# First mixer's position transform from the sum and the difference of the two token tiles

## The chip, the cores and the metric

The kernel runs on one core of one Trainium2 chip. Time is device time in microseconds (us). The core has TensorE (matmuls), VectorE, ScalarE and GpSimd, SyncE, which issues most of the DMAs, and 16 DMA engines, which bring weights from HBM into the on-chip memory. In the profile they are PE (and PEld for its weight loads), DVE, ACT, POOL and SP. Each engine works through its own instructions in order and waits on semaphores for the others.

## The reference, cut to what matters

A trunk of two layers over 256 tokens of width 1024 (two token tiles of 128). Layer 0's mixer is half neighbourhood attention (8 heads), half Fourier mixing: for each of 8 channel groups of 64, the real part of a 2-D DFT over the 256 positions and the 64 channels. Behind each mixer stands a mixture of 32 experts, of which every token uses two.

```
def fourier_mix(u):                                   # u: (1, 256, 512)
    uf = u.reshape(B, S, FN_GROUPS, FN_GROUP_DIM)
    z = jnp.fft.fft2(uf, axes=(1, 3), norm='ortho').real
    return z.reshape(B, S, FN_WIDTH)

def even_mixer(xn, w_in, q_gain, k_gain, rel_bias, w_out):
    u = xn @ w_in
    q, k, v, ub = jnp.split(u, [512, 1024, 1536], axis=-1)
    q, k = rms_norm(heads(q), q_gain), rms_norm(heads(k), k_gain)
    a = neighbourhood_attention(q, k, heads(v), rel_bias)
    b = fourier_mix(ub)
    return jnp.concatenate([a, b], axis=-1) @ w_out

x = x + even_mixer(rms_norm(x, ev_norm), ...)         # layer 0
x = x + hier_moe(rms_norm(x, moe_norm[0]), ...)
x = x + odd_mixer(rms_norm(x, od_norm), ...)          # layer 1
x = x + hier_moe(rms_norm(x, moe_norm[1]), ...)
```

## The kernel before, in words

All engines' programs are written out by hand, one block for each engine, and semaphores tie them together. Memory is cut into eleven slots of 2 MB for weights. SyncE asks for the next expert piece as soon as its slot is free; slots that the first mixer uses for its own tiles come free only as that mixer ends.

The first mixer makes four blocks of 512 columns (q, k, v and the Fourier input) for both token tiles. The Fourier input of tile t is `u_block(t, 3)`: ScalarE writes tile 0's (line 787, semaphore `s_ua`), VectorE tile 1's (line 1234, `s_uv`).

The position transform is a product with cosines and sines at 129 frequencies, which makes 258 columns. `seq_dft(c)` (line 1831) does it for 128 channels at a time, c = 0 to 3, with one matmul for each token tile, both adding into one PSUM bank. ScalarE copies each result out (`copy_f1`, line 796); `channel_dft` (line 1843) then transforms over channels, pair by pair, and VectorE copies that out (`copy_f2`).

Beside it runs attention, a pipeline over heads h = 0 to 7: `scores` of two heads at a time (TensorE), `row_max(h)` (VectorE), `exp_scores(h)` (ScalarE; its first needs a table load of its own), `inv_sum(h)` (VectorE, line 1279), two scalings by the inverse sum (GpSimd, line 648), `probs_T(h)`, the transposes (TensorE, line 1879), `copy_probsT(h)` (ScalarE), `times_v(hp)` for two heads (TensorE), `copy_o(hp)` (VectorE). The projection `out_rows` fills TensorE in between. VectorE's order puts `copy_o(1)` ahead of `inv_sum(6)`, so that head 6's inverse sum waits for the products with v of heads 2 and 3.

Engine orders that the change touches: TensorE's list of calls (lines 1897 and on), ScalarE's list of copies and exponentials (809 and on), and GpSimd's program, which issues the loads of both layers' router weights and of the gate weights (lines 632 to 643) right after the bias mask (line 628), and then scales the eight heads (lines 645 to 649). The last thing it does for this mixer is to multiply the router weights by the norm's gains (line 654).

A matmul over float32 stands in the trace as two records, a transpose as one.

Of the kernel before, what the change touches and what calls it, by code (L numbers as in the profile page):

```python
# [19 lines left out]
P = 128  # L20
F32 = mybir.dt.float32
I32 = mybir.dt.int32
ALU = mybir.AluOpType
# [5 lines left out]
T = 256  # L29
TT = T // P  # L30
# [46 lines left out]
HALF = T // 2 + 1  # L77

C0_SEQ = 0
C0_CH = C0_SEQ + TT * 2 * HALF  # L80
C0_MASK = C0_CH + 3 * P
C0_SIZE = C0_MASK + GRID_W

# [7 lines left out]
def shape_constants():  # L91

    common = np.zeros((P, C_COMMON), np.float32)
    p = np.arange(P)
    common[:, C_IDENT:C_TRI] = np.eye(P)
    common[:, C_TRI:C_ONES] = p[:, None] < p[None, :]
    common[:, C_ONES:C_SLOTID] = 1.0
    common[:, C_SLOTID:C_RANKW] = np.arange(T + CAP)
    common[:, C_RANKW:C_THR] = (EXPERTS - np.arange(EXPERTS)) / (2 * EXPERTS)
    common[:, C_THR:C_COMMON] = CAP * np.arange(1, MAX_ROUNDS + 1) + 0.5  # L100

    l0 = np.zeros((P, C0_SIZE), np.float32)
    t = np.arange(T)
    ang = 2 * np.pi * ((t[:, None] * t[None, 0:HALF]) % T) / T
    norm = 1.0 / np.sqrt(T * 64)
    seq = np.concatenate([np.cos(ang), np.sin(ang)], axis=1) * norm
    l0[:, C0_SEQ:C0_CH] = seq.reshape(TT, P, 2 * HALF).transpose(1, 0, 2).reshape(P, -1)
    c = np.arange(64)
    ang = 2 * np.pi * ((c[:, None] * c[None, :]) % 64) / 64
    for j, m in enumerate((np.cos(ang), -np.sin(ang), np.sin(ang))):  # L110
        for g in range(2):
            o = C0_CH + j * P + 64 * g
            l0[64 * g:64 * g + 64, o:o + 64] = m
    qc = GRID_W - 1 - p % GRID_W
    lo = np.clip(qc - NA_WIN // 2, 0, GRID_W - NA_WIN)
    kc = np.arange(GRID_W)
    ok = (kc[None, :] >= lo[:, None]) & (kc[None, :] < lo[:, None] + NA_WIN)
    l0[:, C0_MASK:C0_SIZE] = np.where(ok, 0.0, NEG)

    l1 = np.zeros((P, C1_SIZE), np.float32)  # L120
    s, tt = p[:, None], t[None, :]
    fw0 = np.where(tt >= s, 0.0, NEG)
    bw1 = np.where(tt <= s + P, 0.0, NEG)
    bw0 = np.where(tt[:, :P] <= s, 0.0, NEG)
    fw1 = np.where(tt[:, :P] >= s, 0.0, NEG)
    l1[:, C1_MASK:C1_SEL] = np.concatenate([fw0, bw1, bw0, fw1], axis=1)
    for h in range(HEADS):
        l1[h % 4 * 32 + h, C1_SEL + h * P:C1_SEL + (h + 1) * P] = 1.0
    return common, l0, l1
# [7 lines left out]
def build(nc, a, out):  # L137
    ctx = ExitStack()
    with ctx:
# [3 lines left out]
        def sem(name):  # L143
            return ctx.enter_context(nc.semaphore(name))
# [145 lines left out]
        s_qn = sem("qk_normed")  # L290
        s_qTp = {"A": sem("qkT_in_psum_A")}
        s_qT = {"A": sem("qkT_copied_A")}
        s_f1 = sem("seq_dft_done")
        s_f1c = sem("seq_dft_copied")
        s_f2 = sem("ch_dft_done")
# [106 lines left out]
        XS = [A["mixT"][:, k * DC // 2 * P:(k + 1) * DC // 2 * P].rearrange("p (c n) -> p c n", c=DC // 2) for k in range(4)]  # L402
        r1_low = A["PT1"]
        AB = A["AB"].rearrange("p (c n) -> p c n", c=4)
        seqdft = A["lcst"][:, C0_SEQ:C0_CH].rearrange("p (t n) -> p t n", t=TT)
        chdft = A["lcst"][:, C0_CH:C0_MASK].rearrange("p (j n) -> p j n", j=3)
        namask = A["lcst"][:, C0_MASK:C0_SIZE]

# [196 lines left out]
        @block.gpsimd  # L605
        def _(pool):
            def bcast(row, n):
                return row.rearrange("(o n) -> o n", o=1).broadcast_to([P, n])

            pool.wait_ge(s_load["x"], 16)  # L610
            pool.wait_ge(s_load["x_low"], 16)
            for t in range(TT):
                pool.tensor_copy(x3[:, t].rearrange("p (c q) -> p c q", c=DC),
                                 x_in[:, t].rearrange("p (q c) -> p c q", c=DC)).then_inc(s_xd, 1)
            pool.wait_ge(*arrived["A", 3])
            for r in range(2):
                for k in range(BIAS_ROWS):


                    base = (k + 5 - r) * REL_C + (REL_C // 2 - (GRID_W - 1))  # L620
                    src = bass.AP(tensor=a["ev_rel_bias"].tensor, offset=base,
                                  ap=[[1, GRID_W], [REL_SIZE, HEADS], [1, GRID_W]])
                    pool.dma_start(bias_a[GRID_W * r:GRID_W * (r + 1), k], src).then_inc(s_load["bias"], 16)

            pool.wait_ge(s_load["bias"], 16 * 2 * BIAS_ROWS)
            pool.wait_ge(s_load["lc0"], 16)
            every = A["bias"].rearrange("p (n k) -> p n k", k=GRID_W)
            pool.tensor_tensor(every, every, namask.unsqueeze(1).broadcast_to([P, BIAS_ROWS * HEADS, GRID_W]),
                               ALU.add).then_inc(s_biasm, 1)
            route = w_route[:, 0:2 * DC * ROUTE].rearrange("p (l c n) -> p l c n", l=2, c=DC)  # L630
            pool.memset(w_route[:, 2 * DC * ROUTE:], 0.0).then_inc(s_rw, 1)
            for l in range(2):
                pool.dma_start(route[:, l, :, 0:GROUPS],
                               a["moe_w_rg"][l].rearrange("(p c) n -> p c n", p=P)).then_inc(s_load["route"], 16)
                pool.dma_start(route[:, l, :, GROUPS:ROUTE],
                               a["moe_w_re"][l].rearrange("(p c) n -> p c n", p=P)).then_inc(s_load["route"], 16)
                pool.dma_start(b_route[:, l * ROUTE:l * ROUTE + GROUPS],
                               bcast(a["moe_b_rg"][l], GROUPS)).then_inc(s_load["route"], 16)
                pool.dma_start(b_route[:, l * ROUTE + GROUPS:(l + 1) * ROUTE],
                               bcast(a["moe_b_re"][l], EXPERTS)).then_inc(s_load["route"], 16)  # L640
            pool.dma_start(w_gates[:, :].rearrange("p (c n) -> p c n", c=DC),
                           a["od_w_in"][0, :, 3072:3104].rearrange("(p c) n -> p c n", p=P)).then_inc(s_load["gates"], 16)
            pool.dma_start(b_gates[:, :], bcast(a["od_gate_bias"][0], 32)).then_inc(s_load["gates"], 16)

            for h in range(HEADS):
                pool.wait_ge(s_rl, h + 1)
                for t in range(TT):
                    pool.tensor_scalar(P_a[:, h % 4, t], P_a[:, h % 4, t],  # L648
                                       A["st"][:, 64 + 2 * h + t:65 + 2 * h + t], None, ALU.mult).then_inc(s_pn, 1)

            pool.wait_ge(s_load["route"], 128)
            pool.wait_ge(s_load["gmoe"], 32)
            each = w_route[:, 0:2 * DC * ROUTE].rearrange("p (k n) -> p k n", n=ROUTE)
            pool.tensor_tensor(each, each, g_dealt[:, 0:2 * DC].unsqueeze(2).broadcast_to([P, 2 * DC, ROUTE]),
                               ALU.mult).then_inc(s_rw, 1)

            pool.wait_ge(used["B"], PIECES)
            pool.dma_start(C["lcst"], a["c_layer1"]).then_inc(s_load["lc1"], 16)  # L658
            pool.wait_ge(s_pp, 10)
            pool.wait_ge(s_ts, 7)  # L660
            pool.tensor_tensor(w_g1[:, lo], w_g1[:, hi], w_g1[:, lo], ALU.subtract).then_inc(s_cg, 1)
            pool.wait_ge(*arrived["C", 5])
            pool.wait_ge(s_pp, 11)
            pool.tensor_tensor(TC3, w_v1[:, hi], w_v1[:, lo], ALU.subtract).then_inc(s_cg, 1)
            pool.wait_ge(*arrived["C", 4])
            pool.wait_ge(s_cg, 2)
            pool.tensor_tensor(w_v1[:, lo], TC3, w_v0[:, lo], ALU.add).then_inc(s_cg, 1)
            pool.wait_ge(s_pp, 15)
            pool.wait_ge(s_ts, 8)
            pool.tensor_tensor(w_v1[:, lo], w_v1[:, hi], w_v1[:, lo], ALU.subtract).then_inc(s_cg, 1)  # L670
# [3 lines left out]
        def _(act):  # L674
# [133 lines left out]

            copy_f1(0)
            copy_f1(1)  # L810
            exp_scores(0)
            copy_f1(2)
            exp_scores(1)
            copy_f1(3)
            exp_scores(2)
            copy_probsT(0)
            exp_scores(3)
# [700 lines left out]
        def _(pe):  # L1518
# [312 lines left out]
            def seq_dft(c):  # L1831

                if c == 0:
                    pe.wait_ge(s_ua["A"], 3)
                    pe.wait_ge(s_uv["A"], 4)
                    pe.wait_ge(s_load["lc0"], 16)
                elif c >= 2:
                    pe.wait_ge(s_f1c, c - 1)
                for t in range(TT):
                    last = mm(mbank(6 + c % 2)[:, 0:2 * HALF], vf_a[:, t, 512 + c * P:512 + (c + 1) * P], seqdft[:, t, :], t == 0, t == 1)  # L1840
                last.then_inc(s_f1, 1)

            def channel_dft(c):
# [57 lines left out]
            seq_dft(2)  # L1901
            seq_dft(3)
            scores(2)
            probs_T(0)
            channel_dft(0)
            channel_dft(1)
            probs_T(1)
            scores(3)
            channel_dft(2)
# [233 lines left out]
```

## Time and profile before

| | |
|---|---|
| median of 3 runs | 1137.54 us (1137.46 to 1137.73) |
| the profiled execution's own time | 1137.76 us |
| its span, first to last instruction | 1135.4 us |
| busy: TensorE matmuls | 848.2 us (75%) |
| busy: VectorE, ScalarE, GpSimd | 268.0, 167.4, 60.8 us (24%, 15%, 5%) |
| DMA moved | 439.27 MB, mean 387 GB/s |
| chain that ended last, by engine | DMA 54%, TensorE 39%, VectorE 3% |

The span runs from the first to the last instruction; the execution's own time is 2.4 us longer. A share of busy time is an average over stages with different limits, so the stage around the change is read by itself: the first mixer, up to about 113 us. A bracket at the end of a timeline row gives the idle time of the engine just before it, and what ended it.

### The profile page before, as it was taken

To read this page: it belongs to the slowest core of one execution; us is meant where nothing else is said; L and a number is where in the kernel's file an instruction comes from. 1 tells how busy PE (TensorE), PEld (TensorE's weight loads), DVE (VectorE), ACT (ScalarE), POOL (GpSimd) and SP (SyncE) were. 2 spreads that over 40 slices of the span, in tenths; PEclk is the share of its full clock that TensorE was granted. 3 is DMA by queue.
4 is the path that set the end of the run, shared out by engine and by line. 5 is a ranking of instruction groups with operands and counts; after the bars stand their busy time and mean duration, and the time that the engine had idled before them with its cause. 6 is when DMAs were issued, how large, how long until landed. Compare 5 with 4: busy or idle time off the path is not lost.

```text
span 1135.4 us, 20340 instructions
## 1 busy us (share of the span) xinstructions
PE 848.2 (75%) x9129; PEld 505.5 (45%) x9129; DVE 268.0 (24%) x810; ACT 167.4 (15%) x457; POOL 60.8 (5%) x52
## 2 busy tenths in 40 slices
PE   9999996656586756566799999956666674656566
PEld 4454663434343434334574556634343442434243
DVE  3651521011002111101267635211110020111111
ACT  2141210001011000101223232101010010101011
POOL 1561000000000000000005000000000000000000
PEclk9999997878779787878999999998887798888888
DMA  9994999999999999999990668999999999999996
GB/s 340 340 338 180 384 423 428 425 429 427 425 428 426 427 427 428 426 427 428 397 361 12 250 287 357 428 427 427 427 427 427 426 426 428 427 427 427 427 427 281
DMA packets 46870, 439.27 MB, mean 387 GB/s; under 512 B 4736, under 2 KB 5984, under 8 KB 21952
## 3 DMA queue, kind: packets, MB, share of 16 engines
q1 hardware_dynamic: 44240, 433.96, 91.7%
q0 software_dynamic: 1088, 2.97, 1.3%
q8 instruction: 72, 1.18, 0.4%
q10 hardware_dynamic: 1456, 1.04, 0.3%
q14 instruction: 14, 0.11, 0.0%
HBM read 436.91 MB, written 1.05 MB: 386 GB/s over the span
## 4 chain that ended last, share of the span: by engine, by line
DMA 54%; PE 39%; DVE 3%; SPq 1%; ACT 1%; issue 1%; POOL 0%; DVEq 0%; ACTq 0%
DMA mem<-in_moe_w_up 45%; PE psum L1520 29%; DMA mem<-in_moe_w_down 7%; PE psum L1796 6%; PE psum L1684 2%; DMA mem<-in_ev_w_in 2%; PE psum L1676 1%; PE psum L1699 1%; SPq L508 0%; PE psum L1537 0%; DVE mem L1081 0%; ACT mem L732 0%; DVE mem L1273 0%; DVE mem L1269 0%; SPq L483 0%
## 5 line engine op out<-in xcount | busy, mean ns | idle before, releaser
L1520 PE MATMUL psum<-mem 128*32 128x256 f32 (+5 forms) x6984 | 582.7, 429 | 264.4 <-DMA mem<-in_moe_w_up 228.1
L1520 PEld LDWEIGHTS psum<-mem 128*32 128x32 f32 (+2 forms) x6984 | 319.7, 130 | 500.4 <-issue 398.9
L1129 DVE TENSOR_TENSOR mem<-psum,mem 128x128 f32<-128x128 f32 x62 | 18.1, 292 | 640.9 <-ACT mem L746 622.4
L746 ACT ACTIVATE mem<-psum 128x128 f32<-128x128 f32 x62 | 17.2, 278 | 511.1 <-PE psum L1520 511.1
L1684 PE MATMUL psum<-mem 32*128 32x256 f32 x1024 | 73.3, 400 | 3.0 <-ACT mem L752 2.0
L1796 PE MATMUL psum<-mem 128*128 128x512 f32 x168 | 74.8, 597 | 0.1
L1520 PE MATMUL psum<-mem,x 128*128 128x128 f32 (+1 forms) x512 | 63.7, 284 | 7.2 <-DVE mem L1081 3.7
L1520 PEld LDWEIGHTS psum<-mem,x 128*128 128x128 f32 x512 | 62.0, 202 | 8.8 <-DVE mem L1081 4.5
L1684 PEld LDWEIGHTS psum<-mem 32*128 32x128 f32 x1024 | 46.2, 184 | 30.7 <-issue 23.4
L1796 PEld LDWEIGHTS psum<-mem 128*128 128x128 f32 x168 | 31.0, 190 | 38.7 <-issue 37.8
L1089 DVE TENSOR_SCALAR mem<-cst,mem 128x128 f32<-128x128 f32 x124 | 37.2, 342 | 20.5 <-PE psum L1676 20.4
L752 ACT COPY mem<-psum 128x256 f32<-128x256 f32 x62 | 23.1, 372 | 100.9 <-PE psum L1520 100.9
L748 ACT COPY mem<-psum 128x256 f32<-128x256 f32 x62 | 23.1, 373 | 66.3 <-PE psum L1676 66.2
L1676 PE MATMUL psum<-cst,mem 128*128 128x128 f32 x128 | 28.5, 305 | 3.3 <-ACT mem L732 3.3
L722 ACT ACTIVATE mem<-psum,g_dealt 128x128 f32<-128x128 f32 x64 | 18.3, 368 | 61.9 <-PE psum L1520 52.3
L1130 DVE STREAM_TRANSPOSE mem<-mem 128x128 f32<-128x128 f32 x62 | 25.1, 405 | 2.1
L1081 DVE TENSOR_SCALAR mem<-cst,mem,small 128x32 f32<-128x32 f32 x108 | 23.5, 294 | 7.4 <-PE psum L1684 7.4
L658 POOL DMA_DIRECT2D mem<-in_c_layer x1 | 0.6, 596 | 460.4 <-PE psum L1520 460.4
L1676 PEld LDWEIGHTS psum<-cst,mem 128*128 128x128 f32 x128 | 13.0, 142 | 24.0 <-issue 20.5
L1096 DVE TENSOR_SCALAR mem<-psum,g_dealt 128x128 f32<-128x128 f32 x64 | 18.0, 344 | 19.4 <-PE psum L1520 17.5
L648 POOL TENSOR_SCALAR mem<-mem 128x256 f32<-128x256 f32 x16 | 14.6, 923 | 14.7 <-DVE mem L1279 14.6
L1424 DVE SCALAR_TENSOR_TENSOR mem<-psum,mem 128x256 f32<-128x256 f32 (+1 forms) x32 | 11.1, 410 | 2.4 <-PE psum L1520 1.5
(213 smaller groups left out, 368.2 us busy)
## 6 DMA issues: line engine op xcount, KB each, us to landing
mem<-in_moe_w_gate SPq DMA_DIRECT2D x64, 2048.0 KB, 47.5
mem<-in_moe_w_up SPq DMA_DIRECT2D x64, 2048.0 KB, 48.1
mem<-in_moe_w_down SPq DMA_DIRECT2D x60, 2048.0 KB, 43.1
mem<-in_od_w_in SPq DMA_DIRECT2D x6, 2048.0 KB, 21.7
mem<-in_ev_w_in SPq DMA_DIRECT2D x3, 2048.0 KB, 19.1
mem<-in_moe_w_down SPq DMA_DIRECT2D x6, 1024.0 KB, 6.8
mem<-in_ev_w_out SPq DMA_DIRECT2D x2, 2048.0 KB, 25.5
mem<-in_od_w_out SPq DMA_DIRECT2D x2, 2048.0 KB, 21.1
```

The source lines that it names most:

```text
L722: nc.scalar.activation(xT_m[:, c], bank(6)[:, c * P:(c + 1) * P], ACT.Copy, scale=g_moe[l][:, c:c + 1]).then_inc(s["xT_a"], 1)
L748: nc.scalar.copy(M["GT"], bank(6)[:, 0:T]).then_inc(s["gtc"], 1)
L752: nc.scalar.copy(M["y"], bank(5)[:, 0:COLS]).then_inc(s["y"], 1)
L1081: ins = V.tensor_scalar(Ss_m[:, t, k], slotid[:, 0:CAP], rk3[:, t, e:e + 1], inv_rms(t), ALU.is_equal, ALU.mult)
L1089: V.tensor_scalar(Gs_m[:, t], slotid[:, 0:CAP].unsqueeze(1).broadcast_to([P, QUAD, CAP]), rk3[:, t, e:e + 1], G3[:, t, e:e + 1], ALU.is_eq ...
L1096: V.tensor_scalar(xT_m[:, c], bank(7)[:, c % 4 * P:(c % 4 + 1) * P], g_moe[l][:, c:c + 1], None, ALU.mult).then_inc(s["xT_v"], 1)
L1129: link(V.tensor_tensor(M["h"], src, M["sg"], ALU.mult))
L1130: V.transpose(hT_m, h_m).then_inc(done, 1)
L1520: return nc.tensor.matmul(out_, lhsT, rhs, start=start, stop=stop)
L1676: last = nc.tensor.transpose(bank(6)[:, t * P:(t + 1) * P], M["Gs"][:, t * P:(t + 1) * P], ident)
L1684: last = nc.tensor.matmul(bank(g)[:, t * COLS:(t + 1) * COLS], M["GT"][g * CAP:(g + 1) * CAP, t * P:(t + 1) * P], M["y"][g * CAP:(g + 1) * ...
L1796: last = nc.tensor.matmul(bank(b_), xs[:, c, :], w[:, c, :], start=first and c == 0, stop=True, skip_group_check=True)
```

## The change

Frequency f of the position transform multiplies token p + 128 by the factor (-1)^f of what it multiplies token p by. So even frequencies can be taken from the sum of the two token tiles and odd ones from their difference, over 128 positions instead of 256. GpSimd forms sum and difference in two tiles that are free at that time. Each `seq_dft(c)` stays at two matmuls, now of 130 and 128 columns, each complete in itself, written to every second column of the same PSUM bank. The constant table loses 258 of its columns.

To free GpSimd for the two additions, the router loads of layer 1 and the gate loads move to a place behind the wait for head 6's inverse sum. ScalarE's second pair of copies each move one place ahead, and on TensorE the transposes of head 0 move behind the first two channel transforms.

```
-    ang = 2 * np.pi * ((t[:, None] * t[None, 0:HALF]) % T) / T
+    ang = 2 * np.pi * ((p[:, None] * t[None, 0:HALF]) % T) / T
...
+    parts = [f(ang[:, k::2]) for k in range(2) for f in (np.cos, np.sin)]
...
+        u_sum, u_diff = A["PT1"], A["PT0"]
...
-            for l in range(2):
+            def route_loads(l):
...                                       (its four loads are unchanged)
-            pool.dma_start(w_gates[:, :].rearrange("p (c n) -> p c n", c=DC),
-                           a["od_w_in"][0, :, 3072:3104].rearrange("(p c) n -> p c n", p=P)).then_inc(s_load["gates"], 16)
-            pool.dma_start(b_gates[:, :], bcast(a["od_gate_bias"][0], 32)).then_inc(s_load["gates"], 16)
+            route_loads(0)
+            pool.wait_ge(s_ua["A"], 3)
+            pool.wait_ge(s_uv["A"], 4)
+            pool.tensor_tensor(u_sum, u_block(0, 3), u_block(1, 3), ALU.add).then_inc(s_ud, 1)
+            pool.tensor_tensor(u_diff, u_block(0, 3), u_block(1, 3), ALU.subtract).then_inc(s_ud, 1)
             for h in range(HEADS):
                 pool.wait_ge(s_rl, h + 1)
+                if h == 6:
+                    route_loads(1)
+                    pool.dma_start(w_gates[:, :].rearrange("p (c n) -> p c n", c=DC),
+                                   a["od_w_in"][0, :, 3072:3104].rearrange("(p c) n -> p c n", p=P)).then_inc(s_load["gates"], 16)
+                    pool.dma_start(b_gates[:, :], bcast(a["od_gate_bias"][0], 32)).then_inc(s_load["gates"], 16)
                 for t in range(TT):
                     pool.tensor_scalar(P_a[:, h % 4, t], P_a[:, h % 4, t],
...
             copy_f1(0)
             copy_f1(1)
+            copy_f1(2)
             exp_scores(0)
-            copy_f1(2)
+            copy_f1(3)
             exp_scores(1)
-            copy_f1(3)
             exp_scores(2)
...
                 if c == 0:
-                    pe.wait_ge(s_ua["A"], 3)
-                    pe.wait_ge(s_uv["A"], 4)
+                    pe.wait_ge(s_ud, 2)
                     pe.wait_ge(s_load["lc0"], 16)
                 elif c >= 2:
                     pe.wait_ge(s_f1c, c - 1)
-                for t in range(TT):
-                    last = mm(mbank(6 + c % 2)[:, 0:2 * HALF], vf_a[:, t, 512 + c * P:512 + (c + 1) * P], seqdft[:, t, :], t == 0, t == 1)
+                both = mbank(6 + c % 2)[:, 0:2 * HALF].rearrange("p (j f) -> p j f", j=2)
+                mm(both[:, :, 0::2], u_sum[:, c * P:(c + 1) * P],
+                   seqdft[:, 0:2 * EVEN].rearrange("p (j f) -> p j f", j=2))
+                last = mm(both[:, :, 1::2], u_diff[:, c * P:(c + 1) * P],
+                          seqdft[:, 2 * EVEN:2 * HALF].rearrange("p (j f) -> p j f", j=2))
                 last.then_inc(s_f1, 1)
...
             scores(2)
-            probs_T(0)
             channel_dft(0)
             channel_dft(1)
+            probs_T(0)
             probs_T(1)
```

## Rows read from the trace of the kernel before

**Rows 1.** The page's 40 slices of the span: busy tenths of the DMA engines.
```profile
DMA  9994999999999999999990668999999999999996
```

**Rows 2.** Chain that ended last: start us, us, engine, what it writes, line.
```profile
52.06 10.30 PE psum L1796 x24
...
65.41 0.38 ACT mem L799
65.80 1.28 ACT L792
...
68.38 0.66 DVE mem L1269 x2
...
74.69 0.70 DVE mem L1273
75.74 1.83 POOL mem L648 x2
77.62 0.66 PE psum L1879 x4
...
97.39 14.95 PE psum L1520 x40
...
158.52 32.48 DMA mem<-in_moe_w_up
```

**Rows 3.** Busy time by stretch: us, engines' busy us (instructions), TensorE clock, DMA share, GB/s.
```profile
62.30:78.20 15.90, 14.09 (x97) 10.93 (x96) 12.85 (x36) 10.39 (x32) 8.20 (x10) 1.00 0.96 333
78.20:113.00 34.80, 34.80 (x119) 16.24 (x119) 6.51 (x18) 7.21 (x18) 8.40 (x9) 1.00 0.57 226
```

**Rows 4.** Timeline of SyncE: start us, us, queue, line, the load that is issued.
```profile
104.05 0.33 SPq L490 DMA_DIRECT2D mem<-in_moe_w_up  x1
...
128.44 0.33 SPq L500 DMA_DIRECT2D mem<-in_moe_w_down  x1
```

**Rows 5.** Groups by form, 46 to 113 us: operands, count, busy us, mean ns, idle before.
```profile
L1520 PE MATMUL psum<-mem 128*128 128x258 f32 x16 | 4.0, 393 | 0.0
```

**Rows 6.** Line 1607, matmuls into scattered PSUM columns: ns shortest/median/longest, first and last start.
```profile
L1607 PE MATMUL psum<-x,cst x8: 379/379/379, 120.3 to 694.7; 128*128 128x256 f32 x8
```

**Rows 7.** Timeline of all engines, 61.8 to 72 us: start, us, engine, line, instruction, [idle before].
```profile
63.36 1.61 PEld L1520 LDWEIGHTS psum<-mem 128*128 128x128 f32 x8 [0.33 <-issue]
...
64.53 0.38 ACT L799 COPY mem<-psum 128x258 f32<-128x258 f32 x1 [13.49 <-PE psum L1520]
...
66.36 1.61 PEld L1520 LDWEIGHTS psum<-mem 128*128 128x128 f32 x8 [0.33 <-issue]
...
68.22 0.17 DVE L1279 RECIPROCAL mem<-mem 128x2 f32<-128x2 f32 x1 [1.38 <-ACT mem L792]
...
70.38 0.66 PE L1879 MATMUL psum<-cst,mem 128*128 128x128 f32 x4 [0.94 <-POOL mem L648]
```

**Rows 8.** Timelines of VectorE and GpSimd: the last Fourier input, a two-input operation of GpSimd.
```profile
58.97 0.75 DVE L1229 SCALAR_TENSOR_TENSOR mem<-psum,small,mem 128x512 f32<-128x512 f32 x1 [2.58 <-PE psum L1796]
...
92.47 1.16 POOL L654 TENSOR_TENSOR w_route<-w_route,g_dealt 128x576 f32<-128x576 f32 x1
```

**Rows 9.** Timeline of GpSimd: first and last of six loads that move.
```profile
58.92 0.90 POOL L633 DMA_DIRECT2D w_route<-in_moe_w_rg  x1
...
62.67 0.55 POOL L643 DMA_DIRECT2D b_gates<-in_od_gate_bias  x1
```

**Rows 10.** Timelines of GpSimd and TensorE: scalings of heads 6 and 7, head 6's transposes.
```profile
88.88 3.63 POOL L648 TENSOR_SCALAR mem<-mem 128x256 f32<-128x256 f32 x4 [6.24 <-DVE mem L1279]
...
91.71 0.60 PE L1879 MATMUL psum<-cst,mem 128*128 128x128 f32 x4
```

**Rows 11.** TensorE's timeline after two pauses; then one stretch as in rows 3.
```profile
205.77 3.66 PE L1520 MATMUL psum<-mem 128*32 128x256 f32 x64 [2.37 <-issue]
...
176.45 5.89 PE L1520 MATMUL psum<-mem 128*32 128x256 f32 x64 [4.47 <-DMA mem<-in_moe_w_up]
...
176.50:181.00 4.50, 4.50 (x44) 2.41 (x48) 0.00 (x0) 0.00 (x0) 0.00 (x0) 0.50 1.02 433
```

More of the change, by code:

```diff
@@ L79 @@
 C0_SEQ = 0
-C0_CH = C0_SEQ + TT * 2 * HALF
+EVEN, ODD = HALF // 2 + 1, HALF // 2
+C0_CH = C0_SEQ + 2 * HALF
 C0_MASK = C0_CH + 3 * P
@@ L103, in shape_constants @@
     t = np.arange(T)
-    ang = 2 * np.pi * ((t[:, None] * t[None, 0:HALF]) % T) / T
+    ang = 2 * np.pi * ((p[:, None] * t[None, 0:HALF]) % T) / T
     norm = 1.0 / np.sqrt(T * 64)
-    seq = np.concatenate([np.cos(ang), np.sin(ang)], axis=1) * norm
-    l0[:, C0_SEQ:C0_CH] = seq.reshape(TT, P, 2 * HALF).transpose(1, 0, 2).reshape(P, -1)
+    parts = [f(ang[:, k::2]) for k in range(2) for f in (np.cos, np.sin)]
+    l0[:, C0_SEQ:C0_CH] = np.concatenate(parts, axis=1) * norm
     c = np.arange(64)
@@ L292, in build @@
         s_qT = {"A": sem("qkT_copied_A")}
+        s_ud = sem("u_tiles_combined")
         s_f1 = sem("seq_dft_done")
@@ L404, in build @@
         AB = A["AB"].rearrange("p (c n) -> p c n", c=4)
-        seqdft = A["lcst"][:, C0_SEQ:C0_CH].rearrange("p (t n) -> p t n", t=TT)
+        seqdft = A["lcst"][:, C0_SEQ:C0_CH]
+        u_sum, u_diff = A["PT1"], A["PT0"]
         chdft = A["lcst"][:, C0_CH:C0_MASK].rearrange("p (j n) -> p j n", j=3)
```

## Prediction

> **What bounds the kernel now.** I read the slices first, then the chain of waits in order of time, then the first mixer engine by engine. The slices show the 16 DMA engines at 9 tenths nearly throughout, with a hole in the fourth slice, 85 to 114 us [rows 1]: two layers of expert weights bound the kernel, and the first mixer is one of the places where the stream stops. In the chain [rows 2] the reader is to see two regimes ahead of the first weight wait at 158.52. Up to 77.62 the chain changes engine: a sequence transform's copy on ScalarE, a table load, exponentials, VectorE's row maxima, GpSimd's scaling, then a transpose. From there on it is TensorE without a break. The stretches agree [rows 3]: TensorE is busy 14.09 of 15.90 us between 62.3 and 78.2, and 34.80 of 34.80 from there to 113.0, while DMA's share falls to 0.57. SyncE's issues say how the mixer's end reaches the kernel's end [rows 4]: the next weights are asked for at 104.05, and the half slot after which the stream no longer pauses at 128.44, both released by work behind the mixer. So a microsecond won or lost in the mixer is a microsecond at the end, one for one. Each part is therefore asked only: what does it do to TensorE's last matmul of the mixer?
>
> **The halved transforms.** Sixteen matmul records of 258 columns become sixteen of 130 or 128 [rows 5]. The dense products run 24 records of 512 columns in 10.30 us, 0.838 ns a column [rows 2]; 258 columns are 0.216 us, 129 are 0.108. Two chunks are 8 records, so each pair loses 0.86 us, both pairs 1.73 us of TensorE. The new outputs go to every second PSUM column. The trace has one scattered write, at line 1607 with a step of 8, and its 256-column records take 379 ns [rows 6], no more than others, so I charge nothing; 0.4 us is the upper end (a quarter more on 1.73 us).
>
> **GpSimd's sum and difference.** They need the last of the two VectorE sums, 58.97 + 0.75 = 59.72 [rows 8]. By then GpSimd has issued layer 0's four route loads and, the four of layer 1 being gone, is idle at 58.92 [rows 9]. Its two additions over 512 columns are not in the trace; its product over 576 columns took 1.16 us [rows 8], so they cost between 1.03 (in proportion) and 1.16 us each. The difference is ready at about 62.0. TensorE comes to it only after the first scores, at 63.36 [rows 7]. Cost nothing, hidden by the scores and the dense product ahead of them; the cover is 1.3 us, so it would show from 1.7 us an addition on. The range is 0 to 1 us, and I take 0. Behind the waiting instruction on GpSimd stands the first scaling, which is not due until 68 us.
>
> **ScalarE's order.** Copy 2 now stands ahead of the first exponential. The table load belongs to that exponential and starts the moment copy 1 ends, 65.80 [rows 2]; VectorE then idles 1.38 us for it until 68.22 [rows 7]. When is copy 2 ready? Copy 0 started 1.17 us after its weights, at 64.53; chunk 2's weights come 3.00 us after chunk 0's [rows 7]. That gives 67.53 before, less 0.86 for the pair ahead and 0.43 for its own half: 66.24. With 0.38 us for the copy the load starts at 66.63, not 65.80: **0.83 us later**. Earlier transforms don't help, because the copy put ahead waits for the third of them. From 68.38 to 74.69 + 0.70 the chain is VectorE's row maxima of heads 2 to 5 with the small copies and sums between them [rows 2], and VectorE is busy 12.85 of the 15.90 us [rows 3], so 0.83 reaches GpSimd's scaling at 75.74 and the transpose at 77.62. Moving the first channel transforms ahead of the first transpose fills TensorE's 0.94 us gap there [rows 7], but TensorE is not what ends this stretch; its gaps only grow. Bounds: if the load slipped into the wait ahead of copy 2, it would run from copy 1's new end, 65.79 - 0.86 = 64.93, to 66.21, and the exponential start at 66.63, 0.46 us earlier than now; so -0.46 to +0.83. I take +0.83, since the load's row follows the copy ahead and is named with the exponential's line.
>
> **The loads moved into head 6.** Six issues on GpSimd's own queue (four route, two gate) ran back to back from 58.92 to 62.67 + 0.55, 4.30 us [rows 9], under cover of an idle engine. Now they stand behind the wait for head 6's inverse sum and ahead of its two scalings. That wait ended at 88.88, released by VectorE's reciprocal; four scalings took 3.63 us, so head 6's pair was ready at 90.70, and TensorE took its transpose at 91.71, with 1.0 us to spare [rows 10]. The 6.24 us of idleness in front of that row are no cover: they lie ahead of the wait, the issues behind it. With 4.30 us put in, the pair is ready at 88.88 + 4.30 + 1.82 = 95.00, and with the 0.05 us from scalings to transpose in the chain (75.74 + 1.83 to 77.62) [rows 2] TensorE starts at 95.05 instead of 91.71: **3.34 us of stall**. Queued behind this transpose are the products with v, the output rows and head 7's transpose, nothing that can go ahead; head 7's pair follows at 96.8, and TensorE, which now goes on from that transpose at 97.39 [rows 2], wants it some 3 us later than now. What the loads bring is wanted only by line 654 and by the stages behind the mixer. Bounds: no stall if the issues leave the arithmetic free, 3.34 if they hold it for their length; I take 3.34, since in these rows each issue begins when the one before it ends.
>
> **What a stall does to the clock.** TensorE ran at 2.4 GHz through the mixer. A 2.37 us pause before 205.77 left the clock alone; a 4.47 us pause before 176.45 was followed by 4.5 us at 0.50 of it, 1.2 GHz [rows 11]. A stall of 3.34 us lies between them. Half of 4.5 us is 2.25 us more, if it falls. The Trainium skill, "TensorE: Matmul & The Clock Gate", section "Why this matters for your kernels", advises against idle gaps between matmul bursts as they return the engine to the low rate; by that rule the sum would be the first rival's, and the trace agrees for its longer pause only.
>
> **Sum.** 0 + 0 + 0.83 + 3.34 = 4.17 us on the profiled execution's 1137.76 gives 1141.93; that execution is 0.22 above the median, so 1141.7 for the median.
>
> **Rivals.** (1) *The clock falls in the stall.* +2.25 us, 1144.0. For: the 4.47 us pause; against: the 2.37 us pause. (2) *The softmax doesn't move late.* The table load overlaps the wait, -0.46 in place of +0.83, with the stall kept: 1140.4. Against it stands the load's row directly behind the copy. (3) *The issues don't hold the scalings.* Then only +0.83 is left: 1138.4. The Trainium skill, "GPSIMD Engine Reference", section "When to use GPSIMD", says that a pair of the engine's cores makes the descriptors of such loads, which would leave the others free. No row of this trace has arithmetic beside an issue. (4) *Faster: the stretch to 78 belongs to TensorE after all.* The transforms' 1.73 and the filled gap's 0.94 would then come off, 2.67 us, and this wins as long as the stall is shorter than that, that is if the issues hold GpSimd for under 1.0 + 2.67 = 3.7 us of the 4.30; with no hold, 1134.9. Against: TensorE's two gaps in that stretch are there because GpSimd was late, and the chain names other engines. (5) *The additions are late* by up to 1 us past their cover: 1142.7.
>
> **How the numbers follow.** Forecast 0.42, clock 0.32, softmax not late 0.10, issues free 0.08, faster 0.04, late additions 0.04. The difference from no change is measurable from 0.2%, 2.3 us, that is outside 1135.3 to 1139.8. The forecast, the clock, the late additions and most of the second rival lie above: 0.85 slower; issues free and the rest 0.11 same; 0.04 faster. The range runs from 1139.4, which takes in the second rival (1140.4) with 1 us of spread, to 1145.0, a clock that stays low 2 us longer than in the row: it holds 0.85 or so.
>
> **What would show it.** In the profile after: transform records of 128 and 130 columns and half the time; ScalarE with three copies in a row, the table load at about 66.6; the transpose of head 3 about 0.8 us later than 77.62; six issues on GpSimd at about 89.7, and in front of head 6's transpose a TensorE gap of over 3 us that ends on GpSimd; the first issue of 104.05 at about 108.2. I am wrong if GpSimd's scalings run beside its issues, if that gap is under 1 us, or if the mixer's end and the kernel's end move by different amounts.

## The result, and the profile after

The changed kernel takes 1143.84 us (median of 5 runs, 1142.87 to 1144.25) against 1137.54: a ratio of 1.0052, 95% interval 1.0042 to 1.0062. It is slower, as forecast. It is 2.1 us slower than the 1141.7 forecast and 0.2 us from the first rival, in which the clock falls in the stall (1144.0). The execution that was profiled took 1143.06 us.

The chain of waits of the changed kernel (columns as in [rows 2]; lines are those of the changed kernel, 11 further down on ScalarE and GpSimd, 13 at the transposes):

```profile
65.75 0.37 ACT mem L810
66.14 1.28 ACT L803
67.44 1.10 ACT mem L803 x4
...
76.06 1.83 POOL mem L659 x2
77.90 0.04 issue
77.94 0.66 PE psum L1892 x4
...
88.62 0.42 DVE mem L1294
...
89.41 0.96 POOL w_route L637
...
93.24 0.54 POOL b_gates L657
...
93.81 1.83 POOL mem L659 x2
95.64 0.04 issue
95.69 1.11 PE psum L1892 x4
96.80 5.63 PE psum L1531 x16
```

Before, the chain never left TensorE after 77.62 [rows 2]. Now it leaves it once more, at 88.62: VectorE's copy, the reciprocals, and then six load issues, one behind the other, ahead of two scalings. The table load stands behind the third copy. GpSimd's timeline shows the same from its side (start, us, engine, line, operation, idle before it):

```profile
59.36 1.26 POOL L649 TENSOR_TENSOR mem<-mem 128x512 f32<-128x512 f32 x1 [1.84 <-DVE mem L1240]
60.58 1.26 POOL L650 TENSOR_TENSOR mem<-mem 128x512 f32<-128x512 f32 x1
...
89.41 0.96 POOL L637 DMA_DIRECT2D w_route<-in_moe_w_rg  x1 [6.71 <-DVE mem L1290]
...
93.23 0.55 POOL L657 DMA_DIRECT2D b_gates<-in_od_gate_bias  x1
93.81 3.62 POOL L659 TENSOR_SCALAR mem<-mem 128x256 f32<-128x256 f32 x4
```

The 6.71 us of idleness end with the wait; the issues come after them, and the scalings after the issues. TensorE's timeline, and three stretches with the columns of [rows 3], show what that costs:

```profile
95.69 1.11 PE L1892 MATMUL psum<-cst,mem 128*128 128x128 f32 x4 [3.48 <-POOL mem L659]
96.73 5.70 PE L1531 MATMUL psum<-mem 128*64 128x256 f32 x16
102.26 0.60 PE L1892 MATMUL psum<-cst,mem 128*128 128x128 f32 x4
```

```profile
92.00:96.00 4.00, 0.52 (x3) 0.32 (x3) 0.00 (x0) 0.00 (x0) 3.97 (x6) 0.93 0.45 73
96.00:99.00 3.00, 3.00 (x13) 1.53 (x12) 0.25 (x1) 0.58 (x1) 2.54 (x3) 0.53 0.00 0
99.00:102.50 3.50, 3.50 (x11) 1.54 (x11) 0.18 (x1) 0.00 (x0) 0.00 (x0) 1.00 0.00 0
```

TensorE pauses 3.48 us in front of head 6's transposes, and from 96 to 99 it has 0.53 of its clock, 1.2 GHz for nearly all of it. Head 6's four transposes take 1.11 us where they took 0.60 [rows 10]. SyncE's first issue behind the mixer moves from 104.05 to 109.53, the half slot from 128.44 to 133.91 [rows 4]:

```profile
109.53 0.33 SPq L493 DMA_DIRECT2D mem<-in_moe_w_up  x1
...
133.91 0.33 SPq L503 DMA_DIRECT2D mem<-in_moe_w_down  x1
```

**A measure inside the trace.** Executions of the kernel before lie between 1136.4 and 1139.1 us, which is wide for terms of 1 us. So the experiments are also read by one stretch of each trace: from the first scores to the start of the projection's last run of 40 matmul records. Before it takes 34.93 us (62.30 to 97.23, the start on TensorE's timeline), after it 40.92 (61.78 to 102.70). The difference of 5.99 has three parts, by the starts of the transposes of heads 3, 6 and 7: up to head 3 16.16 us against 15.32, +0.84; from head 3 to head 6 17.75 against 14.09, +3.66; from head 6 to head 7 6.57 against 5.08, +1.49.

### The profile page after: what moved, and what is told of

The parts are those of the page before. It is cut to its first block, busy times and chain, and to the rows that moved or that the text cites. A ratio compares the mean times of both kernels' runs of the same rounds, so it can differ in the third digit from the quotient of the medians.

```text
span 1141.3 us, 20343 instructions
## 1 busy us (share of the span) xinstructions
PE 852.4 (75%) x9129; PEld 508.0 (45%) x9129; DVE 268.0 (23%) x810; ACT 167.3 (15%) x457; POOL 62.3 (5%) x54
## 4 chain that ended last, share of the span: by engine, by line
DMA 52%; PE 42%; DVE 2%; ACT 1%; SPq 1%; issue 1%; POOL 1%; DVEq 0%
DMA mem<-in_moe_w_up 44%; PE psum L1531 31%; DMA mem<-in_moe_w_down 7%; PE psum L1807 6%; PE psum L1695 2%; PE psum L1687 1%; PE psum L1710 1%; DMA mem<-in_ev_w_in 0%; SPq L511 0%; PE psum L1548 0%; POOL mem L659 0%; DVE mem L1092 0%; PE psum L1892 0%; ACT mem L743 0%; DVE mem L1284 0%
```

## Experiments

The theory: the loss is the issues' place (a stall of some 3.5 us), the clock that falls behind the stall, and the late table load.

**The issues ahead of the wait.** Only their place against one wait differs from the changed kernel.

```
             for h in range(HEADS):
-                pool.wait_ge(s_rl, h + 1)
                 if h == 6:
                     route_loads(1)
                     ...
+                pool.wait_ge(s_rl, h + 1)
                 for t in range(TT):
```

> The changed kernel with head 6's six load issues ahead of the wait for head 6's inverse sum instead of behind it; nothing else. Theory (the issues hold GpSimd's scalings, and the clock falls only because of that stall): the issues run right behind head 5's scalings, about 82.8 to 87.2 us, inside 6.7 us in which GpSimd idled; TensorE's gap of 3.49 us in front of head 6's transposes goes, the clock stays at 2.4 GHz through the mixer, and only the late table load is left: about 1138.4 us. Rival 1 (the clock's cost has another cause): only 3.5 us come off, 1140.4. Rival 2 (the loads cost where they land, not where they are issued): 1143 to 1144, unchanged.

Measured: 1137.58 us, ratio to the kernel before 0.9999 (0.9990 to 1.0008), stretch 35.79 us (62.05 to 97.84). GpSimd and then TensorE in its trace:

```profile
82.92 0.96 POOL L637 DMA_DIRECT2D w_route<-in_moe_w_rg  x1
...
86.75 0.55 POOL L656 DMA_DIRECT2D b_gates<-in_od_gate_bias  x1
89.50 3.62 POOL L659 TENSOR_SCALAR mem<-mem 128x256 f32<-128x256 f32 x4 [2.20 <-DVE mem L1290]
```

```profile
92.32 0.60 PE L1892 MATMUL psum<-cst,mem 128*128 128x128 f32 x4
97.40 0.60 PE L1892 MATMUL psum<-cst,mem 128*128 128x128 f32 x4
```

The same six issues run under GpSimd's idleness; 2.20 us of it are even left. The stall and the slow clock are gone, and with them the whole loss of 6.3 us in time, 5.13 us of it in the stretch. Both rivals fall. What stays in the stretch is +0.86, the softmax's delay.

**The moved loads alone**, in the kernel before:

```
-            for l in range(2):
+            def route_loads(l):
...                                       (its four loads are unchanged)
-            (the two gate loads)
+            route_loads(0)
             for h in range(HEADS):
                 pool.wait_ge(s_rl, h + 1)
+                if h == 6:
+                    route_loads(1)
+                    (the two gate loads)
```

> The kernel before with one part of the change: the six loads moved behind head 6's wait; transforms, copies and transposes as before. Theory: the stall comes with the loads alone, a gap of 3.3 to 3.5 us in front of head 6's transposes; 1137.5 + 3.4 = 1141 without a fall of the clock, up to 1143.2 with one. Rival (the halved transforms, the scattered outputs or the additions bring part of the loss, and the loads less than 2 us): under 1139.5.

Measured: 1142.95 us, ratio 1.0045 (1.0031 to 1.0059), stretch 40.29 us. TensorE:

```profile
95.14 0.66 PE L1884 MATMUL psum<-cst,mem 128*128 128x128 f32 x4 [3.49 <-POOL mem L653]
95.72 6.36 PE L1525 MATMUL psum<-mem 128*64 128x256 f32 x16
101.92 0.60 PE L1884 MATMUL psum<-cst,mem 128*128 128x128 f32 x4
```

Without any halved transform the pause is the same 3.49 us and head 7 follows 6.78 us behind head 6. The transforms have no part in the pause or in the slow clock behind it.

**The stall filled.** Four matmuls into a bank that nobody reads keep TensorE busy while it waits:

```
             out_rows(1, 0, fourier)
+            pe.wait_ge(s_load["cst"], 16)
+            for _ in range(4):
+                mm(mbank(7), ident, cst[:, 0:512])
             probs_T(6)
```

> The changed kernel with four matmuls of 512 columns (8 records, 3.4 us) into a bank that nobody reads, in front of head 6's transposes: TensorE works through the stall and is not late for it. Theory (part of the loss is the clock that falls in the stall): the transposes start when they do now, the clock stays at 2.4 GHz, head 7's transposes follow 5.1 us later as in the kernel before instead of 6.6, and the time falls by 1.5 to 2.3 us, 1141.5 to 1142.3. Rival (the clock is not the cause of the 1.5 us; the work behind the stall is late for another reason): 1143.5 or more.

Measured: 1140.92 us, ratio 1.0030 (1.0018 to 1.0041), stretch 39.50 us.

```profile
91.84 3.60 PE L1531 MATMUL psum<-cst 128*128 128x512 f32 x8
95.49 0.66 PE L1892 MATMUL psum<-cst,mem 128*128 128x128 f32 x4
96.08 4.72 PE L1531 MATMUL psum<-mem 128*64 128x256 f32 x16
100.63 0.60 PE L1892 MATMUL psum<-cst,mem 128*128 128x128 f32 x4
```

Head 6's transposes are no earlier, but head 7's follow after 5.14 us. Useless work makes the kernel 2.9 us faster by the medians, 2.5 by the ratios, whose intervals don't meet (1.0042 to 1.0062 without it); that is more than the forecast 1.5 to 2.3 and than the 1.4 us by which the stretch is shorter than in the traced execution of the changed kernel. Of the 2.67 us between the two traced executions (1143.06 and 1140.39) 1.63 are there when SyncE issues the half slot (133.91 and 132.28); the rest comes behind the mixer, and its cause is open. What the filling shows is the 1.4 us: the second part of the loss is the clock.

**How often the clock falls.** Two more traces of the changed kernel and one of the moved loads alone:

> The changed kernel again, for a second trace. In its first trace the stall delayed head 6's transposes by 3.66 us and the clock that fell behind it cost 1.49 us (head 7's transposes 6.57 us behind head 6's, against 5.08 before), which explains 1143.06 us, that execution's own time, but not the executions at 1143.8 to 1144.3. Theory (the clock stays low longer in those): the delay of 3.66 us is the same in every trace, and the distance from head 6's to head 7's transposes varies with the execution's time, 6.5 to 8.5 us. Rival (the rest of the loss lies elsewhere): that distance is 6.6 us also where the execution takes 1143.8 or more.

> The changed kernel, a third trace. Theory (clock): the distance from head 6's to head 7's transposes is 6.5 to 8.5 us and goes with the execution's time. Rival (elsewhere): 6.6 us whatever the time.

> The kernel before with the moved loads alone, a second trace; its executions took 1141.4 to 1143.8 us, the traced one 1141.86 with 6.78 us from head 6's to head 7's transposes. Theory: the pause is 3.5 us again, and an execution of 1143 or more has a distance of over 7.5 us. Rival: the distance is 6.8 us whatever the time.

Measured: 1142.85, 1141.58 and 1142.49 us, with 6.78, 5.14 and 6.78 us from head 6 to head 7. The second of them:

```profile
95.64 0.66 PE L1892 MATMUL psum<-cst,mem 128*128 128x128 f32 x4 [3.49 <-POOL mem L659]
...
100.78 0.60 PE L1892 MATMUL psum<-cst,mem 128*128 128x128 f32 x4
```

```profile
96.00:99.00 3.00, 3.00 (x15) 1.41 (x14) 0.42 (x1) 0.59 (x1) 2.50 (x3) 1.00 0.00 0
```

The same pause, and the clock stays at 2.4 GHz: this execution took 1141.58 us, the forecast's own case. In five of the six traces with a pause of 3.48 or 3.49 us (the sixth is of the kernel with ScalarE's order back, below) the clock fell, for 1.49 to 1.71 us of loss. In four of these five it fell only after TensorE had gone on, as in the second trace of the changed kernel (columns as in [rows 3]):

```profile
95.73:96.70 0.97, 0.97 (x8) 0.73 (x10) 0.00 (x0) 0.28 (x1) 0.97 (x2) 1.00 0.01 1
97.00:100.00 3.00, 3.00 (x9) 1.21 (x6) 0.42 (x1) 0.00 (x1) 1.59 (x2) 0.50 0.00 0
```

The theory's longer distances, up to 8.5 us, were in no trace, and a constant 6.6 is refuted too. The executions of the changed kernel at 1143.8 and above have no trace; what they lose beyond this stays open.

**A shorter stall.** The gate loads ahead of the wait, the four route loads behind it:

```
             for h in range(HEADS):
+                if h == 6:
+                    (the two gate loads)
                 pool.wait_ge(s_rl, h + 1)
                 if h == 6:
                     route_loads(1)
-                    (the two gate loads)
```

> The changed kernel with the two gate loads ahead of head 6's wait and only the four route loads behind it (0.96 + 0.89 + 0.56 + 0.55 = 2.96 us in its trace). Theory (the stall is the issues' length less 1.0 us, and a pause of 2 us leaves the clock alone): a gap of 2.0 to 2.1 us, the clock at 2.4 GHz, head 7's transposes 5.1 us behind head 6's; the stretch of 34.93 us grows to 37.7 to 37.9; about 1140.4. Rival (any stall brings the clock down): head 7's transposes 6.3 to 6.8 us behind; 1141.6 to 1142.2.

Measured: 1140.14 us, ratio 1.0025 (1.0016 to 1.0034), stretch 39.58 us in the traced execution of 1141.36 us.

```profile
94.21 0.85 PE L1893 MATMUL psum<-cst,mem 128*128 128x128 f32 x4 [1.98 <-POOL mem L660]
95.00 6.11 PE L1532 MATMUL psum<-mem 128*64 128x256 f32 x16
100.94 0.60 PE L1893 MATMUL psum<-cst,mem 128*128 128x128 f32 x4
```

The stall is the issues' length less 1 us again. But in the trace a pause of 1.98 us was followed by the slow clock (6.73 us to head 7), as the rival had it and where a theory built on [rows 11] had none. The median, 1140.14, is the theory's. The eleven executions form two groups, seven at 1139.6 to 1140.3 and four at 1141.4 to 1141.8, and the traced one is of the upper. That the upper group is the one with the fall is a reading; one trace shows it.

**ScalarE's order back** to that of before, in the changed kernel:

```
-            copy_f1(2)
             exp_scores(0)
-            copy_f1(3)
+            copy_f1(2)
             exp_scores(1)
+            copy_f1(3)
```

> The changed kernel with ScalarE's copies in the order of before (copy 2 behind the first exponentials, copy 3 behind the second). Theory (copy 2 ahead of the table load delays the softmax): the load starts with the end of copy 1, about 1.2 us earlier than now, the first exponentials about 0.85 to 1.2 us earlier, head 3's transpose moves by as much, and the time falls by 0.9 to 1.3 us, 1142.5 to 1142.9. Rival (the additions on GpSimd or TensorE's own order set the stretch to 78 us): unchanged within 0.3 us, 1143.5 to 1144.1.

Measured: 1143.57 us, ratio 1.0051 (1.0038 to 1.0065), stretch 40.19 us. In time that is no change that can be told: the median is the rival's, and the executions lie between 1141.5 and 1144.6. In the trace (ScalarE, VectorE, TensorE):

```profile
64.25 1.28 ACT L803 ACT_TABLE_LOAD   x1
...
70.80 0.75 DVE L1280 TENSOR_TENSOR mem<-psum,mem 128x256 f32<-128x256 f32 x2 [0.66 <-PE psum L1892]
...
76.82 0.66 PE L1892 MATMUL psum<-cst,mem 128*128 128x128 f32 x4 [1.64 <-POOL mem L659]
```

The table load starts right behind copy 1, and from the first scores (61.60) to head 3's transposes it is 15.22 us, 0.94 less than in the changed kernel. That confirms the late table load at about the predicted size. VectorE now waits 0.66 us for head 0's transposes, which the change had put behind the channel transforms.

**The halved transforms alone**: issues ahead of the wait, and both orders as before.

> The halved transforms alone: the changed kernel with the six issues ahead of head 6's wait, ScalarE's copies and TensorE's transposes of head 0 in the order of before. From the first scores to the start of the projection's last run of 40 records the kernel before takes 34.93 us (62.30 to 97.23). Theory (the reorderings give the gain of the halved transforms away; with only ScalarE's order undone VectorE still waited 0.66 us for head 0's transpose): this stretch falls to 33.8 to 34.2 us, 0.7 to 1.1 less than before; about 1136.7, in time hardly to be told from before. Rival (the halved transforms bring nothing, since the softmax is bound by VectorE alone): 34.8 to 35.0 us.

> The halved transforms alone, a second trace. The first had the clock fall at 69.57 us, 2.0 us behind the start of a pause of 1.50 us, and the first channel transforms ran at 1.2 GHz (3.59 us for 16 records against 1.95): a stretch of 35.34 us. Theory (the fall hides the gain, and most executions don't have it): without a fall the stretch is 33.7 to 34.2 us, with one 35.3. Rival (the halved transforms alone gain nothing in this order): 34.8 us or more without a fall.

Measured: 1136.08 us, ratio 0.9987 (0.9978 to 0.9996). The first trace and the second, TensorE, and of the second ScalarE's table load:

```profile
69.05 0.66 PE L1892 MATMUL psum<-cst,mem 128*128 128x128 f32 x4 [1.50 <-POOL mem L659]
69.54 3.59 PE L1531 MATMUL psum<-mem 128*128 128x129 f32 x16
```

```profile
61.87 4.38 PE L1531 MATMUL psum<-mem 64*128 64x256 f32 x32
...
69.10 0.65 PE L1892 MATMUL psum<-cst,mem 128*128 128x128 f32 x4 [1.50 <-POOL mem L659]
69.59 1.95 PE L1531 MATMUL psum<-mem 128*128 128x129 f32 x16
...
64.52 1.28 ACT L803 ACT_TABLE_LOAD   x1
```

In both TensorE pauses 1.50 us, longer than the 0.94 of [rows 7], since its transforms end earlier. In the first trace the clock fell behind that pause, the channel transforms took 3.59 us, and the stretch was 35.34. In the second it did not fall: 1.95 us, and a stretch of 34.09 us (to 95.96), 0.84 less than before. So transforms forecast to be 1.73 us shorter bring 0.84 us of time, and the longer pause can take it back. The table load, which stands behind copy 1, starts 2.65 us after the first scores instead of 3.50 [rows 2]: what comes through is the first pair of chunks alone, 0.86 us by the forecast.

**The table load early**, with the halved transforms alone and with the kernel before:

```
             nc.scalar.activation(u_block(0, 3), bank(0), ACT.Copy, ...).then_inc(s_ua["A"], 1)
+            act.wait_ge(s_load["cst"], 16)
+            nc.scalar.activation(small[:, 82:83], ones[:, 0:1], ACT.Exp)
```

> The same, and a one-column exponential on ScalarE right after the copy of tile 0's Fourier input, so that the table load runs in its 13 us of idleness. Theory (the table load is on the path behind copy 1): VectorE's idle time in front of the first inverse sum goes, and the stretch of before's 34.93 us falls by a further 0.4 to 0.6, to 33.3 to 33.7; about 1136.2. Rival (TensorE or GpSimd is next): no shorter than with the halved transforms alone.

> The kernel before with that one-column exponential and nothing else. Theory: VectorE idles 1.38 us for the first exponentials there; with the table in place the first of them starts at the end of copy 1 or of head 0's row maximum, about 65.8 instead of 67.09; the stretch of 34.93 us falls by 0.9 to 1.4, to 33.5 to 34.0, without any change to the transforms; about 1136.4. Rival (the longer transforms hold TensorE, which then sets the stretch): less than 0.5 us.

Measured: 1135.19 us, ratio 0.9980 (0.9971 to 0.9989), stretch 33.45 us (61.62 to 95.07); in the kernel before 1136.36 us, 0.9992 (0.9983 to 1.0001, which takes in no change), stretch 33.92 us (62.35 to 96.27). ScalarE and then TensorE of the first:

```profile
50.38 1.28 ACT L800 ACT_TABLE_LOAD   x1
51.67 0.20 ACT L800 ACTIVATE small<-cst 128x1 f32<-128x1 f32 x1
63.43 0.82 ACT L812 COPY mem<-psum 128x258 f32<-128x258 f32 x2 [11.55 <-PE psum L1533]
64.61 0.51 ACT L805 ACTIVATE mem<-mem 128x256 f32<-128x256 f32 x1 [0.36 <-DVE mem L1287]
```

```profile
68.20 0.66 PE L1894 MATMUL psum<-cst,mem 128*128 128x128 f32 x4 [0.86 <-POOL mem L659]
```

The load runs in ScalarE's idleness at 50 us. One extra instruction of one column takes 1.01 us off the stretch of the kernel before, more than the halved transforms do by themselves (0.84). With the table early the halved transforms add 0.47 us (33.92 to 33.45). This version is faster than both kernels, by 2.4 us than the one before; 1.48 us of that are in the stretch, and the rest is taken up in the last section.

## Why the prediction was right, and where it was off

- *What bounds the kernel; one for one.* Right. The stretch grew by 5.99 us, the issues behind the mixer by 5.5 in the trace's time, in a trace whose first scores start 0.52 us earlier. The kernel's end follows: the span grew by 5.9 us and the execution by 5.30. In all fourteen traces the span ends 1005.9 to 1007.4 us after the half slot is issued, whatever the kernel; that scatter of some 1.5 us behind the mixer is what a single execution can't resolve.
- *The halved transforms, outputs to every second column at no cost.* Right. From the first scores to the third, with all four transforms between, TensorE worked 6.01 us before (62.29 to 68.30) and 4.38 after: 1.63 us less, where 1.73 was forecast. The groups by form have 8 records of 130 columns at 302 ns and 8 of 128 at 274, against 393 for 258 [rows 5]; the channel transforms' 129 columns to adjacent places take 288. It is also right that none of it reaches the path in the changed kernel's order; in the order of before 0.84 us does.
- *GpSimd's additions.* Hidden, as said. Their size was too small: 1.26 us each instead of 1.03 to 1.16; ready at 61.84, wanted at 62.84, so 1.0 us of cover was left where 1.3 had been reckoned. (By the prediction's own rows the cover would have held up to 1.8 us an addition, not 1.7: 59.72 to 63.36 is 3.64.)
- *ScalarE's order.* Right: +0.83 predicted; head 3's transposes come 0.84 later in the changed kernel, and 0.94 earlier with ScalarE's order undone. With the issues' place undone, +0.86 is all that is left. In the execution's time it is not seen; the last section has a reason for it that is not shown.
- *The loads moved into head 6.* Right in the mechanism; 3.34 predicted, 3.66 measured. Of the 0.32, 0.2 us lie between the reciprocal's start and the first issue (88.96 to 89.41, against 0.25 us to a scaling before: 88.63 to 88.88), and 0.1 in the issues (89.41 to 93.81 is 4.40, not 4.30). The rival by which the issues leave the arithmetic free is refuted by the two experiments that move only them.
- *What a stall does to the clock.* This is where the prediction was off, in the chance and not in the mechanism. I put a fall at 0.32 against 0.42 for none, because 3.34 us lies between a pause that left the clock alone and one that did not [rows 11]. Five of six traces with that pause have the fall, and the measured median belongs to this rival. The reading was wrong in kind: I took the pause's length alone for what decides. Of the six falls behind these two stalls of 3.5 and 2 us, one came in the pause (3.23 us from its start) and five after it had ended, up to 1.5 us after; pauses of 1.98 and 1.50 us were followed by one, while 2.37 us [rows 11] and, in the other trace of the same kernel, 1.50 us were not. So behind a pause of this size the clock falls in some executions of a kernel and not in others, and what decides it is open. The price was near: 2.25 us predicted from half of 4.5 us, 1.49 to 1.71 in the traces. That the median lies within 0.2 us of this rival's 1144.0 is in part luck: the three parts come to 6.0 to 6.2 us, the last section's 0.9 comes off them, and some 1 us of the 6.3 has no trace. The Trainium skill, "TensorE: Matmul & The Clock Gate", section "Why this matters for your kernels", advises against idle gaps between bursts of matmuls. Five of the six traces with the 3.5 us pause agree, and so does the filled stall; one kept its clock. The advice is for long gaps, so the shorter pause of [rows 11] doesn't speak against it, as the prediction has it.
- *Faster, if the issues held GpSimd for under 3.7 us of the 4.30.* They held it for 4.40. Of the 2.67 us 0.84 come off, and only in the order of before; the rest of the stretch to 78 did not belong to TensorE.

## What to carry to other kernels

Idle time shown in front of a row ends with that row's wait: work put behind the wait is on the path, but for what was to spare there (1.0 us here), and work put ahead of it is free as long as it fits (4.40 of 6.71 us here). Here one line's place was worth 6.3 us in 1138, and in time all of the loss. Count every issue of a moved load as time on the engine that issues it, and the clock after the stall as part of the stall's price. A halved piece of work pays only where something on the path waits for it; here a table load moved into idleness paid more than the halving.

## What was not expected

Useless matmuls in a stall made the kernel faster, and a pause of 1.50 us was followed by the slow clock in one execution and not in the next.

In the ten traces of kernels with the smaller constant table the execution's own time is 1.76 to 1.85 us longer than its span (1143.06 and 1141.3 for the changed kernel), in the four with the full table 2.29 to 2.36 (1137.76 and 1135.4 before). All executions whose span is on record agree: 1.74 to 1.85 us against 2.20 to 2.36. The first scores of the ten start at 61.57 to 62.05, of the four at 61.93 to 62.35. Together that is some 0.9 us on average for the ten, which the forecast didn't have and which would hide the 0.84 of the late table load in the time of the kernel with the issues ahead of the wait; that it does is not shown. No experiment separates the table from the rest of the change, so its cause is open.
